# Products of a half-size scheme accumulated in three places of PSUM, and value tiles moved to the front of the second projection

### What is the reference?

```python
def _even_layer(...):                                  # first layer
    hn = _rmsnorm(x, pre_g)
    proj = jnp.einsum('bld,de->ble', hn, w_in)         # q, k, v, og, ig, fg, z, xr, gr
    ...

def _odd_layer(...):                                   # second layer
    hn = _rmsnorm(x, pre_g)
    proj = jnp.einsum('bld,de->ble', hn, w_in)
    q, k, v, r, alow = _split(proj, ODD_SPLITS)
    qh = _heads(q) * (G_DK ** -0.5); kh = _heads(k); vh = _heads(v)
    lg = log_sigmoid(einsum('blr,rk->blk', alow, a_up) + a_b) / G_TAU
    ...                    # later, in chunks: b = cumsum(lg); q * exp(b), k * exp(-b)
```

### What does the change do?

First, products that share a term are accumulated in PSUM. Products 1, 6, 7 and 4 of a pair are added up by PE in one place, 5 and 3 in another, and 2 is alone in a third. Between two of them ACT or DVE reads the partial sum. A pair now has 4 copies by ACT and 3 additions by DVE, where it had 1 copy and 7 additions. Both projections use it. The order of the products changes with it.

Second, stage C computes 6 plain tiles, all of v (copied out by ACT), and then 21 pairs: 8 of one q and one k tile with their decays, 8 of r, 5 of the remaining v. All token sums are made during the 6 plain tiles. The small gate matmuls for q and k tiles 2 to 7 run between the products of the pairs, in two blocks of 512 columns, with the last 48 columns of all six made beforehand.

```diff
 class HalfProducts:
     def order(self, p):
-        return "1265374" if p else "5412637"
+        return "1265734" if p else "5126374"
     def out(self, p, product):
-        s = (self.at(p, product) + 1) % 4
+        s = {1: p % 2, 6: p % 2, 7: p % 2, 4: p % 2, 2: 1 - p % 2, 5: 2, 3: 2}[product]
         return self.G.ps[:, 2 * s:2 * s + 2, 0:HC // 2]
     def product(self, pe, p, product):
+        opens = product in (1, 2, 5)
...
-                    ins = pe.matmul(bank[:, half, :], a[:, k, :], b[:, k, cols], start=(k == 0 and j == 0),
-                                    stop=(k == KH - 1 and j == 2))
+                    ins = pe.matmul(bank[:, half, :], a[:, k, :], b[:, k, cols], start=(opens and k == 0 and j == 0),
+                                    stop=(k == KH - 1 and j == 2), skip_group_check=True)
     def products(self, pe, p, hook=None):
         for i, name in enumerate(self.order(p)):
-            if q == 2:
-                pe.wait_ge(self.G.psum_free[0], (self.first + 1) // 2)
-            if q >= 4:
-                self.wait_read(pe, (q - 4) // 7, int(self.order((q - 4) // 7)[(q - 4) % 7]))
+            if i == 4 and hook:
+                hook()
+            if name == "1":
+                if p:
+                    self.wait_added(pe, p - 1, 2)
+                else:
+                    pe.wait_ge(self.G.psum_free[0], (self.first + 1) // 2)
+            elif name == "2":
+                if p:
+                    self.wait_copied(pe, p - 1, 4)
+            elif name == "6":
+                self.wait_copied(pe, p, 1)
+            elif name == "5":
+                if p:
+                    self.wait_added(pe, p - 1, 3)
+            elif name == "7":
+                self.wait_copied(pe, p, 6)
+            elif name == "3":
+                self.wait_copied(pe, p, 5)
+            else:
+                self.wait_added(pe, p, 7)
...
+    def act_pair(self, act, p, tiles, more, finish, after_first=lambda: None, late=lambda: None):
         if p:
+            self.split_lower_hi(act, p)
+            finish(p - 1, 1)
+            self.copy(act, p, 1, tiles)
+            after_first()
+        else:
+            self.copy(act, p, 1, tiles)
+            self.copy(act, p, 5, tiles)
+        if more:
+            self.split_upper_hi(act, p + 1)
+        self.copy(act, p, 6, tiles)
+        if p:
+            self.copy(act, p, 5, tiles)
+        late()
+        if more:
+            self.split_sums_hi(act, p + 1)
+        finish(p, 0)
+        self.copy(act, p, 4, tiles)
...
+    def dve_pair(self, dve, p, tiles, more, finish, middle=lambda: None):
         if p:
+            self.split_sums_lo(dve, p)
             self.split_lower_lo(dve, p)
+            finish(p - 1, 1)
+        self.add(dve, p, 2, tiles)
+        middle()
+        if more:
+            self.sum_weights(dve, p + 1)
+        if p:
+            self.add(dve, p, 7, tiles)
+        if more:
             self.split_upper_lo(dve, p + 1)
+        self.add(dve, p, 3, tiles)
...
 def stage_project_c(...):
-        HP = HalfProducts(S, G, a, a, "pc", C_V0, C_TILE, (ta, tb, tc, td), spilled, 8)
-        NPAIR = 16
+        HP = HalfProducts(S, G, a, a, "pc", C_PLAIN + 1, C_TILE, (ta, tb, tc, td), spilled, C_PLAIN // 2)
+        NPAIR = 21
...
+                HP.t_his(act, 0)
+                soft(0)
+                HP.t_his(act, 1)
+                v_tile(1)
+                exps(0)
+                HP.t_his(act, 2)
+                HP.t_his(act, 3)
+                v_tile(2)
+                soft(1)
...
+                token_sums(0)
+                chain(0)
+                token_sums(1)
+                G.split_lo(dve, 3, 1)
+                token_sums(2)
+                token_sums(3)
+                G.split_lo(dve, 4, 0)
...
+                    HP.dve_pair(dve, p, (upper, lower), p + 1 < NPAIR, finish,
+                                (lambda: chain(p + 1)) if 1 <= p < 7 else (lambda: None))
...
+                    HP.products(pe, p, gate_rounds(p + 2) if p < 6 else None)
```

More of the change, by code:

```diff
@@ L420, with __init__ @@
 class Projection:
-    def __init__(self, S, a, name, w_d):
-        self.S, self.w_d = S, w_d
+    def __init__(self, S, a, name, w_d, skip=0):
+        self.S, self.w_d, self.skip = S, w_d, skip
         self.raw = [a.sb(f"{name}_w_raw{s}", [P, KT, P]) for s in range(2)]
@@ L442, in load @@
             sp.wait_ge(self.w_lo_ready, n - 1)
-        sp.dma_start(self.raw[s][:], self.w_d[bass.ds(n, 1), :, :, :].rearrange("o p k f -> p (o k) f")
+        tile = n + self.skip if self.skip and n else n
+        sp.dma_start(self.raw[s][:], self.w_d[bass.ds(tile, 1), :, :, :].rearrange("o p k f -> p (o k) f")
                      ).then_inc(self.w_loaded[s], 16)
@@ L601, in out, with wait_copied, wait_added @@
     def out(self, p, product):
-        s = (self.at(p, product) + 1) % 4
+        s = {1: p % 2, 6: p % 2, 7: p % 2, 4: p % 2, 2: 1 - p % 2, 5: 2, 3: 2}[product]
         return self.G.ps[:, 2 * s:2 * s + 2, 0:HC // 2]
[L606 to L613, removed]
+    def wait_copied(self, eng, p, what):
+        eng.wait_ge(self.copied, 4 * p + ("1654" if p else "1564").index(str(what)) + 1)
+    def wait_added(self, eng, p, product):
+        eng.wait_ge(self.added, 3 * p + ("273" if p else "237").index(str(product)) + 1)
     def product(self, pe, p, product):
+        opens = product in (1, 2, 5)
         w, t = {1: ("A11", "B11"), 2: ("A12", "B21"), 3: (2, "B22"), 4: ("A22", 4), 5: (0, 1), 6: (1, 2), 7: ("S3", 3)}[product]
@@ L645, in products, with copy, add, wait_tile @@
             self.product(pe, p, int(name))
-    def copy(self, act, p, product, dst):
+    def copy(self, act, p, product, tiles):
+        upper, lower = tiles
+        dst, s = {1: (upper[0], 0), 6: (upper[1], 0), 5: (lower[1], 1), 4: (lower[0], 1)}[product]
+        act.wait_ge(self.spilled[s], 32 * (self.before + p))
         act.wait_ge(self.done, self.at(p, product))
         act.activation(dst, self.out(p, product), ACT.Copy).then_inc(self.copied, 1)
-    def add(self, dve, p, product, dst, x, after):
+    def add(self, dve, p, product, tiles):
+        upper, lower = tiles
+        dst, copied = {2: (upper[0], 1), 7: (lower[1], 5), 3: (upper[1], 6)}[product]
+        self.wait_copied(dve, p, copied)
         dve.wait_ge(self.done, self.at(p, product))
-        if after:
-            dve.wait_ge(self.added, 7 * p + after)
-        dve.tensor_tensor(dst, self.out(p, product), x, ALU.add).then_inc(self.added, 1)
+        dve.tensor_tensor(dst, self.out(p, product), dst, ALU.add).then_inc(self.added, 1)
+    def wait_tile(self, eng, p, m):
+        self.wait_added(eng, p, (3, 7)[m])
+        self.wait_copied(eng, p, (6, 4)[m])
+        if m == 0:
+            self.wait_added(eng, p, 2)
     def t_sums(self, dve, i):
@@ L723, in t3_lows @@
         dve.sem_inc(self.t_ready, 1)
[L725 to L739, removed]
-        if p:
-            self.split_lower_lo(dve, p)
[L742 to L759, removed]
-            self.split_upper_lo(dve, p + 1)
[L761 to L769, removed]
@@ new lines, in dve_pair @@
+    def dve_pair(self, dve, p, tiles, more, finish, middle=lambda: None):
+        if p:
+            self.split_sums_lo(dve, p)
+            self.split_lower_lo(dve, p)
+            finish(p - 1, 1)
[3 more added lines that the diff above has]
+            self.sum_weights(dve, p + 1)
+        if p:
+            self.add(dve, p, 7, tiles)
+        if more:
+            self.split_upper_lo(dve, p + 1)
+        self.add(dve, p, 3, tiles)
+        if not p:
+            self.add(dve, p, 7, tiles)
+        finish(p, 0)
+        if not more:
+            finish(p, 1)
@@ L1027, in _ @@
                         if kind == "v":
-                            spill(HP.added, HP.ready(p)[m], m, h, A_SLOT[kind] + m)
+                            HP.wait_tile(sp, p, m)
+                            spill(HP.done, 7 * p + 6 + m, m, h, A_SLOT[kind] + m)
                         else:
@@ L1128, in finish @@
                         return
-                    act.wait_ge(HP.added, HP.ready(p)[m])
+                    HP.wait_tile(act, p, m)
                     if kind == "k":
@@ L1251, in z_gate @@
                     kind, h = kind_of(p)
+                    if kind != "z":
+                        return
                     dve.wait_ge(sigmoid_ready, 2 * h + m + 1)
@@ L1258, in _ @@
                 for p in range(NPAIR):
[L1259 to L1262, removed]
+                    HP.dve_pair(dve, p, (upper, lower), p + 1 < NPAIR, z_gate)
             @block.gpsimd
@@ L2430 @@
 A_POOL_LINKS = 13
-C_TILE = [C_V0 + 16 + 2 * p for p in range(8)] + [C_V0 + 2 * p for p in range(8)]
-C_SPILLED = [32 * (8 + 8 + 2 * h + 2) for h in range(H)]
+C_PLAIN = 6
+C_TILE = [1 + 2 * p for p in range(8)] + [C_V0 + 16 + 2 * p for p in range(8)] + [C_V0 + C_PLAIN + 2 * p for p in range(5)]
+C_SPILLED = [32 * (3 + pairs) for pairs in (10, 17, 19, 21)]
```

(231 more changed lines are left out.)

42 lines of the change are left out of this document (12 added, 30 removed).

### What did one profiled run look like?

The page is one execution under the profiler, slowest core; times in us unless marked ns, Lnnn a source line. Parts: engine busy times, 40 slices in busy tenths (PEclk is TensorE's granted clock), DMA queues, the critical chain, the costliest instruction groups (busy, mean ns, idle before and its releaser), DMA issues. The chain is left out here.

```text
span 2096.4 us, 33284 instructions
## 1 busy us (share of the span) xinstructions
PE 2027.8 (97%) x12862; PEld 1803.7 (86%) x12862; DVE 1239.6 (59%) x2206; ACT 798.4 (38%) x1501; POOL 320.3 (15%) x442
## 2 busy tenths in 40 slices
PE   7999999999999799999979999999999799999998
PEld 7999999999999677787659999999999677777774
DVE  5466676645564666666646557676655465455544
ACT  5555543323231544444345344332212343333323
POOL 0000000000000532242210000000000452323222
PEclk9999999999999999999979999999999899999999
DMA  3121232443333754555332332444433544545442
GB/s 141 56 63 51 65 103 76 149 155 93 114 102 102 244 175 161 173 166 190 102 133 76 98 88 84 139 137 134 117 95 112 181 173 165 183 164 182 161 155 73
DMA packets 211496, 268.92 MB, mean 128 GB/s; under 512 B 49396, under 2 KB 157172, under 8 KB 209304
## 3 DMA queue, kind: packets, MB, share of 16 engines
q1 hardware_dynamic: 211352, 266.95, 39.9%
HBM read 172.72 MB, written 94.18 MB: 127 GB/s over the span
## 5 line engine op out<-in xcount | busy, mean ns | idle before, releaser
L657 DVE TENSOR_TENSOR pa_stage<-pa_ps,pa_stage 128x536 f32<-128x536 f32 x110 | 77.0, 712 | 119.3 <-PE pa_ps L624 111.0
L657 DVE TENSOR_TENSOR pc_stage<-pc_ps,pc_stage 128x536 f32<-128x536 f32 x110 | 77.0, 712 | 100.4 <-PE pc_ps L624 79.3
L471 PE MATMUL pa_ps<-a_XT_hi,pa_w_hi 128*128 128x358 f32 x576 | 133.2, 340 | 0.3 <-PEq L204 0.3
L471 PE MATMUL pa_ps<-a_XT_hi,pa_w_lo 128*128 128x358 f32 x576 | 125.9, 327 | 0.0
L471 PE MATMUL pa_ps<-a_XT_lo,pa_w_hi 128*128 128x358 f32 x576 | 125.8, 326 | 0.0
L624 PE MATMUL pc_ps<-c_XT_hi,pc_w_hi 128*128 128x268 f32 x384 | 110.2, 287 | 0.0
L624 PE MATMUL pa_ps<-a_XT_hi,pa_w_lo 128*128 128x268 f32 x384 | 110.1, 287 | 0.0
L624 PE MATMUL pc_ps<-c_XT_hi,pc_w_lo 128*128 128x268 f32 x384 | 110.1, 287 | 0.0
L624 PE MATMUL pc_ps<-c_XT_lo,pc_w_hi 128*128 128x268 f32 x384 | 110.1, 287 | 0.0
L624 PE MATMUL pa_ps<-a_XT_lo,pa_w_hi 128*128 128x268 f32 x384 | 110.0, 286 | 0.0
L624 PE MATMUL pa_ps<-a_XT_hi,pa_w_hi 128*128 128x268 f32 x384 | 109.8, 286 | 0.0
(11 more groups left out here) (581 smaller groups left out, 6000.8 us busy)
## 6 DMA issues: line engine op xcount, KB each, us to landing
pa_w_raw<-in_w_a SPq DMA_DIRECT2D x57, 512.0 KB, 4.6
pc_w_raw<-in_w_c SPq DMA_DIRECT2D x49, 512.0 KB, 4.5
scr_c<-pc_stage SPq DMA_DIRECT2D x48, 512.0 KB, 3.2
scr_a<-pa_stage SPq DMA_DIRECT2D x40, 512.0 KB, 3.2
mc_sample_state<-in_s SPq DMA_DIRECT2D x32, 512.0 KB, 4.6
out_s_s<-mc_sample_state SPq DMA_DIRECT2D x32, 512.0 KB, 2.8
ma_sample_state<-in_c SPq DMA_DIRECT2D x32, 257.0 KB, 4.1
out_c_s<-ma_sample_state SPq DMA_DIRECT2D x32, 257.0 KB, 2.6
```

Source lines behind the costliest of these rows:

```text
L471: ins = pe.matmul(self.ps[:, 3 * s + t, 0:TC], w[:, k, :], x[:, k, t * TC:(t + 1) * TC], start=(k == 0 and j == 0), stop=(k == KT - 1 and ...
L657: dve.tensor_tensor(dst, self.out(p, product), x, ALU.add).then_inc(self.added, 1)
```

### What were the times without the change?

| | before |
|---|---|
| time, median of 3 runs | 2098.28 us (2097.23 to 2099.08) |
| time of the profiled execution | 2098.2 us |
| span of the profiled execution | 2096.4 us |
| PE busy | 2027.8 us (97%) |
| DVE busy | 1239.6 us (59%) |
| ACT busy | 798.4 us (38%) |
| stage A, first matmul of the pairs | 354.0 us |
| stage C, first matmul of the plain tiles | 1108.8 us |
| stage C, first matmul of the pairs | 1304.6 us |
| stage C, last matmuls start | 1637.5 us |

### Faster or slower?

The edit cost 1.0% of the run time.

| | before | after |
|---|---|---|
| time, median | 2098.45 us (4 runs, 2097.23 to 2099.08) | 2121.35 us (4 runs, 2116.8 to 2121.82) |
| ratio | | 1.0105 (95% interval 1.0087 to 1.0122) |
| span of the profiled execution | 2096.4 us | 2119.3 us |
| PE busy | 2027.8 us | 2025.7 us |
| DVE busy | 1239.6 us | 1188.9 us |

A forecast was written before the change was run, and what follows sets the result against it. PE was taken to set the pace where the change acts. From 2098.45 us, 14.5 us less PE work in stage C, with 2.5 us taken off that gain for new waits, gave 2086.3 us, range 2081.5 to 2092.5 us.

The forecast's parts named there:

- Ten plain tiles become five pairs, 14.5 us less PE work: Stage C: two plain tiles take 23.6 us, a pair 20.7 us, so five such replacements save 5 x 2.9 = 14.5 us.
- Steady pairs hide a copy of 0.62 us in the 3.0 us of the product between: Pairs: PE reopens an old sum after its 0.62 us copy; one product between, 3.0 us, should hide it in steady pairs.
- Stage A stays as it is: Stage A: it keeps its 168 matmuls per pair, so no change in its time was expected.
- 1 us for the first pair of each of the two projections: First pair of each projection: may wait 1 us for copy 1, which stands behind the last token splits.
- the 2.5 us that I took off for all new waits: Whole kernel: 2.5 us taken off the gain for third-tile weights, about 1.5 us, and first-pair waits, 1 us.
- with one other product between: Pairs: PE opens a product on an old sum after its copy, one other product, 3.0 us, lying between.
- The six plain tiles lose 1.5 us: Stage C's plain tiles, 71 us: about 1.5 us of waiting, for the third tile's weights behind the first decay chain.
- The narrow place: Stage C's six plain tiles, 71 us: some 55 us of DVE work, with waits on ACT like 3.54 us between.
- The 1.5 us for the third tile's weights: Stage C's plain tiles: the third tile's weights wait about 1.5 us behind the first decay chain.
- The strongest way to the other side: Stage C: operands 2 us late in 8 decay pairs, 6 us lost in plain tiles; 22 us waits, 2106 us; chance slower 0.03.

### Why was the prediction wrong?

The prediction was 2086.3 us, faster by 12; the kernel took 2121.35 us and was slower by 23. The main cause is that PE now waits in the middle of its sums for partial results to be read (ACT copies four of them in each pair, DVE adds three), and the readings stand in ACT's and DVE's programs behind operations that wait for DMAs or for other things that nobody needs yet. Changing only the order of those operations and the places where PE asks, with the same matmuls and the same copies, brought the kernel from 2121.35 to 2089.03 us, which is 9 us faster than before (2098.11 us, measured beside it). There were four such mends: the copy after product 6 ahead of the split of the next pair's weights, the gate matmuls later in the plain tiles, the copy after product 1 of each first pair ahead of the last token split, and the first pair's additions ahead of the sums of the next pair's weights.

Point by point:

- *Ten plain tiles become five pairs, 14.5 us less PE work.* The matmul rates held. Without waits a pair took 20.82 us in stage C, and 21.28 where the two gate blocks stand in it. In the kernel with all four mends stage C took 520.1 us, 8.9 less than before, with about 6 us of waits and half clock left in it, so the term stands, at its size.
- *Steady pairs hide a copy of 0.62 us in the 3.0 us of the product between.* This step failed. It set the copy's own duration against the gap and not the time at which ACT comes to it. In one pair of r (the gate of the second layer) ACT waited 6.29 us for the next pair's weights right ahead of the copy after product 6. The eight pairs of r and the first pair of v behind them took 21.6 to 22.2 us each; in stage A the four pairs that follow a z pair (whose tiles have a gate, too) took 21.7 to 21.8 instead of 20.85. With this copy put ahead of the weight split all of them came back to 20.82 us in stage C and 20.85 in stage A, and the kernel to 2107.98 us, 13.4 us of the loss.
- *Stage A stays as it is.* This step failed, too. The stage lost 11.0 us, 3.7 in the four pairs that follow a z pair and 7.3 in its first pair (28.1 us against 20.8; 29.8 and 29.9 us in two other kernels with the same stage A). There PE waited 2.5 us for the copy after product 1, which stands behind the last token splits and a table load of 1.28 us, then 1.2 us for the copy after product 6 and 1.5 us for the addition of product 7, with a stretch at half clock after the first. I had put 1 us on it. (I named that 1 us for the first pair of each of the two projections, but the 2.5 us that I took off for all new waits hold it once.) The premise "with one other product between" was also untrue for the first pair: its order is 5, 1, 2, 6, 3, 7, 4, so product 4 adds to the place of 7 directly after it, and even with all four mends PE waits 0.9 us there.
- *The six plain tiles lose 1.5 us.* The narrow place was named, the size was off by a factor of eight: 12 us. I counted what DVE has to do and when the weights would be split. I left out that a gate matmul in the middle of a tile waits for ACT to read the first one, in a program where that reading stands behind token splits, copies of v and weight splits. PE waited 2.63 us for it in the first tile and 5.38 in the third, and lost about 1.6 us more after each at half clock. Asked later in the tile, they gave 8.0 us back. The 1.5 us for the third tile's weights came true (1.6 us) once PE was no longer held up ahead of it.
- *The strongest way to the other side*, given 0.03, was that ACT and DVE, each in fixed order, hand PE its operands 2 us late in each of the eight pairs with decays and cost 6 us in the plain tiles, 2106 us in all. The fixed orders were the cause, but the things that came late in the pairs were readings of partial sums, not operands, and mostly in other pairs: five of the eight with decays lost nothing and two lost 0.9 and 0.2 us. The pairs of r, the pairs that follow a z pair, and the first pairs lost, where a gate or a slow load comes between.

The accumulation by itself gave nothing. With it alone DVE was busy 80 us less than before (1159.4 us against 1239.6) and ACT 48 us more (846.8 against 798.4), neither of which sets the end, and the kernel took 2126.26 us. What it buys is PSUM: a place is two of the program's eight banks, three places leave two free, and the gate matmuls that run inside the pairs go there. What it costs is slack between a product and its reading: before, a place was written again four products later; now the next product of the same sum comes two products later, and directly after in one case of the first pair.

The kernel with the first three of the mends took 2091.05 to 2102.36 us over ten runs. Its granted clock over the span was 0.985 in the fastest and 0.977 to 0.979 in the four above 2100 us. The kernel with all four shows the same in four runs: 2085.3 us at 0.985, and 2094.31 us at 0.978. So PE spent more of the slower runs at half clock; what sets that was not looked into.

### What carries over to other kernels?

When a result is read in the middle of an accumulation, ask not how long the reading takes but what stands ahead of it in its engine's program and what each of those waits for. Put an operation that frees something for the busiest engine ahead of every operation that waits for a DMA of the next round. And mend all such places before judging: with one of them gone PE runs into the next, as in the first pair of stage A, where a wait of 2.5 us for a copy was taken away and one of 8.0 us for an addition came up; a change that saves 14 us of matmuls can look like a loss of 23.

### What did the runs show of the hardware?

The longer waits cost more than their length. After the wait of 2.63 us in the first plain tile, three matmuls of 358 columns took 0.90 us from start to start instead of 0.50, and after twelve matmuls the old pace was back:

```profile
1130.68 0.65 PE L472 MATMUL pc_ps<-c_XT_hi,pc_w_lo 128*128 128x358 f32 x3
1133.96 0.67 PE L2769 MATMUL pc_ps<-pc_alow,pc_a_up 80*128 80x358 f32 x1 [2.63 <-ACT wout_c_early L2592]
1134.43 1.10 PE L472 MATMUL pc_ps<-c_XT_hi,pc_w_hi 128*128 128x358 f32 x3
1135.32 1.10 PE L472 MATMUL pc_ps<-c_XT_lo,pc_w_hi 128*128 128x358 f32 x3
1136.21 1.10 PE L472 MATMUL pc_ps<-c_XT_hi,pc_w_lo 128*128 128x358 f32 x3
1137.11 0.80 PE L472 MATMUL pc_ps<-c_XT_hi,pc_w_hi 128*128 128x358 f32 x3
1137.75 0.49 PE L472 MATMUL pc_ps<-c_XT_lo,pc_w_hi 128*128 128x358 f32 x2
```

That is the lower of the engine's two clock levels, 1.2 against 2.4 GHz, and the granted clock over the plain tiles was 0.94. It cost 1.6 us here, 1.6 us behind the wait of 5.38 us and 1.4 us in stage A's first pair behind the wait of 2.50 us, where product 6 took 4.42 us instead of 2.97. The waits of 0.5 to 1.1 us in the pairs of r had nothing of the kind behind them (granted clock 1.00). The page "TensorE: Matmul & The Clock Gate" of the Trainium skill (section "Part 1: The HAM clock gate") describes a gate that halves PE's clock by how busy it has lately been; the trace agrees, with 0.90 us after 0.50 us for the same three matmuls.
